# 136 tokens in the dense U phase in place of 144, with the other 56 of the dense V tokens by gathered rows in three classes

## The chip, the core and the metric

The kernel runs on one core of a Trainium2 chip. The metric is the device time in microseconds of one execution, a median over runs. Engines are named as in the profile: PE (TensorE), PEld (its weight loads), DVE (VectorE), ACT (ScalarE), POOL (GpSimd), SP (SyncE, which only issues transfers here).

## The reference

One decoder layer on 256 tokens with a model width of 2048: a hybrid attention mixer, a cross-attention into 256 memory tokens, and a PEER layer, each followed by a layer norm. The change touches the PEER layer alone. There each token and each of 8 heads picks the 16 best of 128 × 128 experts, so a token has 128 (expert, gate) pairs. An expert is one row of `peer_u` and one of `peer_v` (16,384 rows of 2048 floats, 8 KB each).

```python
u = exp_u[eidx]
v = exp_v[eidx]
a = jax.nn.gelu(jnp.einsum('td,thkd->thk', xb, u).astype(jnp.float32))
return jnp.einsum('thk,thkd->td', (gw * a).astype(dt), v)
```

## The kernel before, in words

The mixer and the cross-attention end at about 612 us. What follows is PEER, in two phases over the two tables, with the 256 tokens split into three groups.

**Dense U, dense V: tokens 0 to 143 (`NU = 144`).** In the U phase the whole of `peer_u` is streamed through SBUF in 128 chunks of 1 MB (128 experts each). For each chunk (`unit`, L1007) PE forms the products of its 128 experts with all 144 tokens: 16 f32 matmuls of 128 × 128 × 144, which the profile counts as 32 passes. ACT applies gelu (L1352, L1354), and DVE multiplies with the gate matrix (`chunk_gates`, L1955). The gate matrix is built in SBUF from one-hot products, four tokens at a time (`quad`, L1022, with one-hots by DVE, L1936 and L1939): the first `DENSE_Q = NU/4 = 36` quads are interleaved with chunks from chunk `CHOICE_S = 27` on, 12 of a chunk's 16 tiles for each quad. Ahead of that DVE is busy with the top-16 choice.

**Gathered U, dense V: tokens 144 to 191 (48 tokens, up to `ND = 192`).** Their 128 × 48 rows of `peer_u` are fetched by indirect DMA: one gather fetches 128 rows, 1 MB, into one of `BUFS = 3` row buffers, and DVE forms 128 dot products with the tokens' own rows (L1825). The tokens come in classes, `CLASSES = (32, 16)`: in a class of n tokens each partition holds one token's row, and the 128 partitions hold 128/n copies (pieces) of the n rows, so a class of n tokens takes n gathers. The tokens' rows lie in `hrow`, one tile for all classes. For each class POOL loads it anew from DRAM (`class_rows`, L636) with 128/n transfers, once the class before is used up. `FIRST = 48` gathers in all. Their gelu (at chunk `BGELU_AT`), a product by PE that brings pairs back to token order (at `TURN_AT`, L1044), and the last 12 quads (from `FINISH_AT`) follow late in the U phase.

**Gathered U and V: tokens 192 to 255 (`NS = 64`).** 64 gathers of `peer_u` rows (L677) and, after a gelu (at V chunk `WGELU_AT`), 64 of `peer_v` rows, which DVE adds up with their weights (L1831). They use the same buffers and one more load of `hrow` (two pieces of 64 rows, L675).

So 48 + 64 + 64 = 176 gathers of 1 MB go beside the 256 chunks of the stream.

**V phase.** `peer_v` is streamed in 128 chunks too. ACT rounds each chunk to a high part (L1397), DVE takes the rest (`split_low`, L1971), and PE adds 20 matmuls of 512 columns per chunk into PSUM (L1055 to L1068), for the 192 dense V tokens.

**What sets the order.** Each engine's program is written out, with semaphores between. SP streams the chunks in order; a transfer waits until the chunk that held its slot has been used (12 slots until the choice is done, then 6; in V 5, later 7). POOL issues the gathers in order: gather n waits until DVE has used gather n − 3. DVE decides how fast gathers go: its program takes them in fixed places, `gathers(upto)`, by three functions: 4 before the quads (`IN_CHOICE`), 28 by the end of the quads (`IN_QUADS`, `in_quads`), 76 by the end of the U phase (`IN_U`, `in_units`), and the other 100 in equal steps over V chunks 0 to 120 (`in_chunks`). DVE executes in order, so a gather that has not landed holds up what stands behind it. Three `ga` buffers lie between ACT's gelu and `chunk_gates`.

Of the kernel before, what the change touches and what calls it, by code (L numbers as in the profile page):

```python
# [21 lines left out]
P = 128  # L22
# [39 lines left out]
NS = T - ND  # L62
NU = 144
NB = ND - NU
PAIRS = PEER_H * TOPK
# [3 lines left out]
GATHERS = PAIRS * NS // P  # L69
CLASSES = (32, 16)  # L70
SETS = [PAIRS * tokens // P for tokens in CLASSES]
FIRST = sum(SETS)
PIECES = [P // tokens for tokens in CLASSES]
BUFS = 3
# [40 lines left out]
QUADS = ND // QUAD  # L115
CHOICE_S = 27
STEPS = 12
# [3 lines left out]

BGELU_AT, TURN_AT, FINISH_AT = 88, 91, 94
WGELU_AT = 44


IN_CHOICE, IN_QUADS, IN_U = 4, 28, 76
WGELU_ROW = FIRST + GATHERS
# [26 lines left out]
def first_set(c):  # L154

    return sum(SETS[:c])
# [68 lines left out]
def build(nc, a):  # L225
    with ExitStack() as ctx:
# [52 lines left out]
        with ExitStack() as c0:  # L279
            oh1 = sb("oh1", [P, HOTS, QUAD, P], c=c0)  # L280
            oh2 = sb("oh2", [P, HOTS, QUAD, P], c=c0)
            idxT = sb("idxT", [P, 3, T], c=c0)
            spread_w = sb("spread_w", [P, len(CLASSES), P], c=c0)
        with ExitStack() as c0:
# [80 lines left out]
        share = sb("share", [P, sum(PIECES)])  # L365
        take = sb("take", [P, NB])
        ga = sb("ga", [P, TEMPS, NU])
        sb("fill_back", [P, (3 * 160 + 16 * 160 + 2 * 32 - (3 * NU + 16 * NU + 2 * FIRST + sum(PIECES) + NB))])
        with ExitStack() as c2:
# [4 lines left out]

        SQUARES = [P, PEER_H, TOPK, TOPK]

        def weights(k):
# [200 lines left out]
        def _(pool):  # L578
# [71 lines left out]
            for n in range(FIRST):  # L650
                if n >= BUFS:
                    pool.wait_ge(row_used, n - BUFS + 1)
                if n == BUFS:
                    class_indices(1)
                    for half in range(2):
                        pool.dma_start(eidx[half * NS:(half + 1) * NS, :],
                                       eix[NS:P, half * GATHERS:(half + 1) * GATHERS]).then_inc(eidx_landed, 16)
# [6 lines left out]
                if n == SETS[0]:  # L664
                    pool.wait_ge(eidx_landed, 16 * sum(PIECES) + 32)
                if n == SETS[0] + BUFS - 1:
                    class_rows(1)
                pool.indirect_dma_start(rows[:, n % BUFS, :], None, a["peer_u"],  # L668
# [17 lines left out]
        def _(pe):  # L686
# [352 lines left out]
            for k in range(QUADS_S, CHUNKS):  # L1039
                if k == TURN_AT:  # L1040
                    pe.wait_ge(weighted_ready, 1)
                    for c, n in enumerate(CLASSES):
                        at = sum(CLASSES[:c])
                        last = pe.matmul(bank[2][:, at:at + n], spread_w[:, c, :], take[:, at:at + n], start=True, stop=True)  # L1044
                    last.then_inc(weights_psum, 1)
                if FINISH_AT <= k < FINISH_AT + QUADS - DENSE_Q:
                    quad(DENSE_Q + k - FINISH_AT)
                unit(k, (DENSE_Q * STEPS % KO if k == QUADS_S else 0, KO))
# [387 lines left out]
        def _(dve):  # L1436
# [371 lines left out]
            def gathered(n):  # L1808
                b, k = n % BUFS, (n - FIRST) % GATHERS
                if n == 0:  # L1810
                    dve.wait_ge(hrow_landed, 16 * PIECES[0])
                if n == SETS[0]:
                    dve.wait_ge(hrow_landed, 16 * sum(PIECES))
                if n == FIRST:
# [173 lines left out]
            for k in range(QUADS_S, CHUNKS):  # L1988
                if k == BGELU_AT + 1:
                    st.settle()  # L1990
                    dve.wait_ge(bpair_gelu, 1)
                    for c in range(len(CLASSES)):
                        e, s, shape = sum(PIECES[:c]), first_set(c), [P, PIECES[c], SETS[c]]
                        ins = dve.tensor_tensor(spread_w[:, c, :].rearrange("p (e f) -> p e f", e=PIECES[c]),
                                                share[:, e:e + PIECES[c]].unsqueeze(2).broadcast_to(shape),
                                                bpair[:, s:s + SETS[c]].unsqueeze(1).broadcast_to(shape), ALU.mult)
# [136 lines left out]
```

## Time and profile before

| | before |
|---|---|
| median of 3 runs | 1806.81 us (1802.96 to 1808.49) |
| the profiled execution | 1805.1 us, its span 1803.4 us |
| PE busy | 1750.6 us, 97% of the span |
| DVE busy | 1295.1 us, 72% |
| ACT, POOL busy | 647.4 us (36%), 409.4 us (23%) |
| moved by DMA | 579.68 MB, a mean of 321 GB/s |

PE's mean granted clock over the span is 0.994. Two shares in the page are averages over stages with different limits, and a busy PE is not one that sets the end: the slices and the busy time by stage say more. The choice lies from about 620 to 722 us, the quads from 726 to 861, the rest of the U phase up to 1181, the V phase from 1185 to 1774, and the last norm behind it. The DMA share is the mean busy share of the core's 16 DMA engines; it goes slightly above 1 where they are full.

### The profile page before, as it was taken

How to read it: one execution, taken by the hardware profiler on the slowest of the kernel's cores; microseconds unless marked ns; L12 is line 12 of the kernel's file. 1: busy time of each engine (PE TensorE's matmuls, PEld its weight loads, DVE VectorE, ACT ScalarE, POOL GpSimd, SP SyncE). 2: the span in 40 equal slices, each digit the busy share in tenths (PEclk: the TensorE clock that was granted, in tenths of full speed). 3: DMA queues.
4: the chain of work that ended last, by engine and by line, in shares of the span. 5: the costliest groups of instructions: out<-in, count | busy, mean ns of one | idle time of the engine just before them, and what ended most of it. 6: DMA issues, size and time to landing. Idle time of an engine off the chain costs nothing.

```text
span 1803.4 us, 25422 instructions
## 1 busy us (share of the span) xinstructions
PE 1750.6 (97%) x10428; PEld 1521.4 (84%) x10428; DVE 1295.1 (72%) x1823; ACT 647.4 (36%) x1033; POOL 409.4 (23%) x290
## 2 busy tenths in 40 slices
PE   7999999999999999999998999999999999999995
PEld 6888888888788999999998899977777777777773
DVE  6544555568584399899344474479999899999996
ACT  5434555444534101212000020044545554455441
POOL 1000123000000012111221211123334455555530
PEclk9999999999999999999999999999999999999998
DMA  9654433756335697999999999999999999999992
GB/s 353 244 177 176 150 139 119 297 192 227 128 142 228 229 367 281 375 386 389 358 388 421 383 420 418 421 355 412 421 422 421 421 421 421 420 420 415 421 375 103
DMA packets 81091, 579.68 MB, mean 321 GB/s; under 512 B 9568, under 2 KB 9632, under 8 KB 11728
## 3 DMA queue, kind: packets, MB, share of 16 engines
q1 hardware_dynamic: 52848, 374.37, 52.9%
q0 software_dynamic: 28128, 203.69, 28.0%
q8 instruction: 83, 1.36, 0.3%
q14 instruction: 32, 0.26, 0.0%
HBM read 573.73 MB, written 4.19 MB: 320 GB/s over the span
## 4 chain that ended last, share of the span: by engine, by line
PE 87%; DMA 7%; DVE 3%; ACT 1%; issue 1%; POOL 0%; SPq 0%; DVEq 0%; ACTq 0%
PE bank L1007 22%; PE bank L704 11%; PE bank L721 10%; PE bank L1055 6%; PE bank L1057 6%; PE bank L1065 6%; PE bank L1068 6%; PE bank L1066 6%; PE bank L706 6%; DMA slots<-in_stream 5%; PE bank L1022 2%; DMA hrow<-h_rows 1%; DMA rows<-in_peer_v,eidx 1%; PE bank L944 1%; DMA act_raw<-in_xT 1%
## 5 line engine op out<-in xcount | busy, mean ns | idle before, releaser
L1007 PE MATMUL bank<-h2T,slots 128*128 128x144 f32 x3744 | 470.7, 287 | 12.4 <-DMA slots<-in_stream 10.2
L1007 PEld LDWEIGHTS bank<-h2T,slots 128*128 128x128 f32 x3744 | 462.4, 190 | 14.9 <-ACT ga L1352 9.9
L704 PE MATMUL bank<-act_split,ring_hi 128*128 128x512 f32 x896 | 318.1, 399 | 10.3 <-DVE ring_lo L1456 10.0
L1445 DVE TENSOR_TENSOR ring_lo<-ring_raw,ring_hi 128x2048 fp32r<-128x2048 f32 x90 | 205.9, 2291 | 137.8 <-ACT ring_hi L1122 137.5
L1825 DVE SCALAR_TENSOR_TENSOR rows<-rows,hrow 128x2048 f32<-128x2048 f32 x112 | 256.0, 2285 | 56.3 <-DMA hrow<-h_rows 28.8
L706 PE MATMUL bank<-act_split,ring_lo 128*128 128x256 f32 x896 | 251.2, 280 | 0.0
L677 POOL DMA_INDIRECT rows<-in_peer_v,eidx x64 | 190.1, 2970 | 166.8 <-DVE hrow L1831 146.5
L704 PEld LDWEIGHTS bank<-act_split,ring_hi 128*128 128x128 f32 x896 | 169.0, 189 | 50.4 <-DVE act_split L1456 9.6
L1122 ACT CAST ring_hi<-ring_raw 128x2048 fp32r<-128x2048 f32 x90 | 171.9, 1910 | 92.9 <-PE bank L721 73.6
L677 POOL DMA_INDIRECT rows<-in_peer_u,eidx x64 | 104.5, 1633 | 295.2 <-DVE rows L1825 294.3
L706 PEld LDWEIGHTS bank<-act_split,ring_lo 128*128 128x128 f32 x896 | 170.0, 190 | 0.1
L721 PE MATMUL bank<-ring_hi,act_split 128*128 128x512 f32 x512 | 160.7, 393 | 0.0
L1831 DVE SCALAR_TENSOR_TENSOR hrow<-rows,wpair,hrow 128x2048 f32<-128x2048 f32 x63 | 148.0, 2349 | 11.9 <-DMA rows<-in_peer_v,eidx 10.9
L1068 PE MATMUL bank<-low_slots,w_split 128*128 128x512 f32 x384 | 151.0, 393 | 0.0
L1057 PE MATMUL bank<-low_slots,w_split 128*64 128x512 f32 x384 | 150.2, 391 | 0.0
L1352 ACT ACTIVATE ga<-bank 128x144 f32<-128x144 f32 (+13 forms) x101 | 27.7, 275 | 314.6 <-PE bank L1007 302.1
L721 PEld LDWEIGHTS bank<-ring_hi,act_split 128*128 128x128 f32 x512 | 96.9, 189 | 20.1
L668 POOL DMA_INDIRECT rows<-in_peer_u,eidx_b x48 | 49.4, 1030 | 225.0 <-DVE rows L1825 218.5
L721 PE MATMUL bank<-ring_lo,act_split 128*128 128x512 f32 x256 | 100.2, 391 | 0.0
L609 POOL TENSOR_SCALAR z<-z,rr 128x128 f32<-128x128 f32 (+1 forms) x48 | 35.9, 763 | 260.7 <-DVE rr L1575 256.7
L1397 ACT CAST high_a<-slots 128x2048 fp32r<-128x2048 f32 x33 | 62.9, 1907 | 70.9 <-PE bank L1057 49.8
L1955 DVE TENSOR_TENSOR w_back<-ga,w_back 128x144 f32<-128x144 f32 x64 | 19.4, 307 | 94.8 <-ACT ga L1352 94.8
(295 smaller groups left out, 2881.1 us busy)
## 6 DMA issues: line engine op xcount, KB each, us to landing
slots<-in_stream SPq DMA_DIRECT2D x213, 1024.0 KB, 12.8
ring_raw<-in_stream SPq DMA_DIRECT2D x91, 1024.0 KB, 4.8
grown<-in_stream SPq DMA_DIRECT2D x32, 1024.0 KB, 12.8
front_slots<-in_stream SPq DMA_DIRECT2D x7, 1024.0 KB, 15.7
w<-in_w SPq DMA_DIRECT2D x4, 1024.0 KB, 8.8
spill_slots<-in_stream SPq DMA_DIRECT2D x4, 1024.0 KB, 14.8
gb<-in_ln_g POOLq DMA_DIRECT2D x3, 1024.0 KB, 9.8
gb<-in_ln_b POOLq DMA_DIRECT2D x3, 1024.0 KB, 11.7
```

The lines of the kernel that those rows point to most:

```text
L677: pool.indirect_dma_start(rows[:, n % BUFS, :], None, table, bass.IndirectOffsetOnAxis(ap=eidx[:, k:k + 1], axis=0)).then_inc(row_landed[n ...
L704: pe.matmul(bank[n % 2][:, :], hi[:, k * P:(k + 1) * P], act_split[:, k].rearrange("p c t -> p (c t)"), start=(k == 0), stop=False, skip_g ...
L706: last = pe.matmul(bank[n % 2][:, 0:T], lo[:, k * P:(k + 1) * P], actT_hi[:, k, :], start=False, stop=(k == KO - 1), skip_group_check=True)
L721: last = pe.matmul(outs[t][:, :], act[x][:, k, t * P:(t + 1) * P], ring[w][:, r, j * 512:(j + 1) * 512], start=(q == 0 and j == 0 and n == 0),
L1007: last = pe.matmul(bank[(N_U + k) % 2][:, 0:NU], u_slot(k)[:, ko * P:(ko + 1) * P], h2T[:, ko, :], start=(ko == 0), stop=(ko == KO - 1))
L1055: pe.matmul(rest[:, :], w_split[:, c % RW, W_PAIR:W_PAIR + P], hi[:, cols], start=first, stop=False, skip_group_check=True)
L1057: return pe.matmul(rest[0:NS, :], w_split[:, c % RW, P:ND], lo[:, cols], start=False, stop=final, skip_group_check=True)
L1068: return pe.matmul(whole[:, :], w_split[:, c % RW, 0:P], lo[:, cols], start=False, stop=final, skip_group_check=True)
L1122: act.copy(ring_hi[:, r, :], ring_raw[:, r, :]).then_inc(hi_ready, 1)
L1445: dve.tensor_tensor(ring_lo[:, r, :], ring_raw[:, r, :], ring_hi[:, r, :].bitcast(F32), ALU.subtract).then_inc(lo_ready, 1)
L1825: ins = dve.scalar_tensor_tensor(out=rows[:, b, :], in0=rows[:, b, :], scalar=1.0, in1=hrow[:], op0=ALU.mult, op1=ALU.mult, accum_out=to)
L1831: ins = dve.scalar_tensor_tensor(out=hrow[:], in0=rows[:, b, :], scalar=wpair[:, k:k + 1], in1=hrow[:], op0=ALU.mult, op1=ALU.add)
```

## The change

Eight tokens (136 to 143) leave the first group for the second. Every U matmul has 136 columns in place of 144. The gathered U rows become three classes of 32, 16 and 8 tokens, 56 gathers in place of 48, and `hrow` is loaded once more, in 16 pieces of 8 rows. The index tile and the spread of the weights are made for a third class. The number of quads that are interleaved goes from 36 to 34, and 14 follow late in place of 12. `FIRST` becomes 56, and all counts of gathers go from 176 to 184. DVE's places: 4 before the quads, 32 by their end, 78 by the end of the U phase, and 106 over V chunks 0 to 120.

```diff
-NU = 144
+NU = 136
-CLASSES = (32, 16)
+CLASSES = (32, 16, 8)
-CHOICE_S = 27
+CHOICE_S = 28
-BGELU_AT, TURN_AT, FINISH_AT = 88, 91, 94
-WGELU_AT = 44
-IN_CHOICE, IN_QUADS, IN_U = 4, 28, 76
+BGELU_AT, TURN_AT, FINISH_AT = 94, 97, 99
+WGELU_AT = 48
+IN_CHOICE, IN_QUADS, IN_U = 4, 32, 78
...
                 if n == BUFS:
-                    class_indices(1)
+                    for c in range(1, len(CLASSES)):
+                        class_indices(c)
...
-                if n == SETS[0] + BUFS - 1:
-                    class_rows(1)
+                for c in range(1, len(CLASSES)):
+                    if n == first_set(c) + BUFS - 1:
+                        class_rows(c)
...
-                        last = pe.matmul(bank[2][:, at:at + n], spread_w[:, c, :], take[:, at:at + n], start=True, stop=True)
+                        last = pe.matmul(bank[2][:, at:at + n], spread_of(c), take[:, at:at + n], start=True, stop=True)
...
-                if n == SETS[0]:
-                    dve.wait_ge(hrow_landed, 16 * sum(PIECES))
+                for c in range(1, len(CLASSES)):
+                    if n == first_set(c):
+                        dve.wait_ge(hrow_landed, 16 * sum(PIECES[:c + 1]))
...
-                        ins = dve.tensor_tensor(spread_w[:, c, :].rearrange("p (e f) -> p e f", e=PIECES[c]),
+                        ins = dve.tensor_tensor(spread_of(c).rearrange("p (e f) -> p e f", e=PIECES[c]),
```

On POOL, in the U phase, the loads of `hrow` stand between the gathers (`rows`). Before, from the first gathers after the gates' load on:

```order
L668 DMA rows<-in_peer_u,eidx_b 128x2048 x28
L636 DMA hrow<-h_rows 16x2048 x8
L668 DMA rows<-in_peer_u,eidx_b 128x2048 x14
L677 DMA rows<-in_peer_u,eidx 128x2048 x2
L675 DMA hrow<-h_rows 64x2048 x2
```

And with the change:

```order
L675 DMA rows<-in_peer_u,eidx_b 128x2048 x28
L641 DMA hrow<-h_rows 16x2048 x8
L675 DMA rows<-in_peer_u,eidx_b 128x2048 x16
L641 DMA hrow<-h_rows 8x2048 x16
L675 DMA rows<-in_peer_u,eidx_b 128x2048 x6
L684 DMA rows<-in_peer_u,eidx 128x2048 x2
L682 DMA hrow<-h_rows 64x2048 x2
```

Eight more gathers stand there, and a third load with 16 issues lies 16 gathers behind the second.

On DVE, among the quads (`oh` are the one-hots, `w_front` the gate products, `bpair` the dot products of a gather). Before:

```order
L1948 TENSOR_TENSOR w_front<-bank,w_front 128x36x4
L1955 TENSOR_TENSOR w_front<-ga,w_front 128x48
L1825 SCALAR_TENSOR_TENSOR rows,bpair<-rows,hrow 128x2048
L1936 TENSOR_SCALAR oh<-iota_row,idxT 128x128 x4
L1939 TENSOR_TENSOR oh<-iota_row,idxT 128x512
L1948 TENSOR_TENSOR w_front<-bank,w_front 128x36x4
L1825 SCALAR_TENSOR_TENSOR rows,bpair<-rows,hrow 128x2048
L1936 TENSOR_SCALAR oh<-iota_row,idxT 128x128 x4
L1939 TENSOR_TENSOR oh<-iota_row,idxT 128x512
L1948 TENSOR_TENSOR w_front<-bank,w_front 128x37x4
L1955 TENSOR_TENSOR w_front<-ga,w_front 128x56
L1936 TENSOR_SCALAR oh<-iota_row,idxT 128x128 x4
```

And with the change:

```order
L1956 TENSOR_TENSOR w_front<-bank,w_front 128x36x4
L1963 TENSOR_TENSOR w_front<-ga,w_front 128x44
L1833 SCALAR_TENSOR_TENSOR rows,bpair<-rows,hrow 128x2048
L1944 TENSOR_SCALAR oh<-iota_row,idxT 128x128 x4
L1947 TENSOR_TENSOR oh<-iota_row,idxT 128x512
L1956 TENSOR_TENSOR w_front<-bank,w_front 128x37x4
L1963 TENSOR_TENSOR w_front<-ga,w_front 128x48
L1833 SCALAR_TENSOR_TENSOR rows,bpair<-rows,hrow 128x2048
L1944 TENSOR_SCALAR oh<-iota_row,idxT 128x128 x4
L1947 TENSOR_TENSOR oh<-iota_row,idxT 128x512
L1956 TENSOR_TENSOR w_front<-bank,w_front 128x37x4
L1833 SCALAR_TENSOR_TENSOR rows,bpair<-rows,hrow 128x2048
```

Before, every third quad has no gather behind it (24 gathers in 36 quads); with the change three quads in a row have one (28 in 34).

## Rows read from the trace of the kernel before

**Rows 1.** The page's 40 slices of the span.
```profile
PE   7999999999999999999998999999999999999995
...
PEclk9999999999999999999999999999999999999998
DMA  9654433756335697999999999999999999999992
GB/s 353 244 177 176 150 139 119 297 192 227 128 142 228 229 367 281 375 386 389 358 388 421 383 420 418 421 355 412 421 422 421 421 421 421 420 420 415 421 375 103
```

**Rows 2.** Busy us by stretch: PE, PEld, DVE, ACT, POOL; PEclk, DMA share, GB/s.
```profile
612.00:720.00 108.00, 107.57 (x883) 107.58 (x884) 99.12 (x448) 13.67 (x34) 16.41 (x24) 1.00 0.85 323
720.00:860.00 140.00, 140.00 (x1171) 140.00 (x1170) 124.76 (x289) 28.63 (x126) 23.71 (x26) 1.00 0.98 383
861.00:891.00 30.00, 30.00 (x247) 30.00 (x246) 11.79 (x19) 2.50 (x9) 3.75 (x4) 1.00 0.97 377
930.00:1037.00 107.00, 96.25 (x765) 94.02 (x765) 47.33 (x72) 6.80 (x24) 21.03 (x19) 1.00 1.01 405
1037.00:1165.00 128.00, 128.00 (x1056) 128.00 (x1055) 70.72 (x123) 16.47 (x54) 18.10 (x20) 1.00 1.01 420
1450.00:1600.00 150.00, 149.99 (x650) 114.56 (x649) 143.70 (x94) 74.72 (x99) 81.37 (x28) 1.00 1.01 420
```

**Rows 3.** The same view: a fill of slots, and two loads of hrow.
```profile
650.00:660.00 10.00, 10.00 (x84) 10.00 (x84) 9.86 (x9) 0.87 (x3) 0.00 (x0) 1.00 1.02 421
895.00:910.00 15.00, 15.00 (x125) 15.00 (x124) 0.00 (x0) 0.87 (x3) 0.99 (x1) 1.00 1.02 234
995.00:1015.00 20.00, 15.67 (x127) 15.30 (x126) 3.47 (x8) 1.29 (x5) 2.17 (x4) 1.00 1.01 335
```

**Rows 4.** PE's timeline, U phase: start, us, instructions, idle time before and its releaser.
```profile
913.06 23.79 PE L1007 MATMUL bank<-h2T,slots 128*128 128x144 f32 x192 [1.68 <-ACT ga L1352]
...
942.20 4.16 PE L1007 MATMUL bank<-h2T,slots 128*128 128x144 f32 x32 [0.80 <-DMA slots<-in_stream]
...
1157.83 23.32 PE L1007 MATMUL bank<-h2T,slots 128*128 128x144 f32 x189
```

**Rows 5.** The chain of waits from the choice into the quads: start, us, what.
```profile
619.84 101.92 PE bank L1007 x832
...
726.34 0.89 PE bank L1022 x8
727.23 2.94 PE bank L1007 x24
```

**Rows 6.** DMA from 722 to 861 us, the quads.
```profile
DMA packets 7370, 53.28 MB, mean 383 GB/s; under 512 B 848, under 2 KB 880, under 8 KB 880
```

**Rows 7.** DVE's groups from 722 to 861 us: a gather's product and its read-out.
```profile
L1825 DVE SCALAR_TENSOR_TENSOR rows<-rows,hrow 128x2048 f32<-128x2048 f32 x24 | 54.8, 2281 | 0.0
...
L1825 DVE DVE_READ_ACCUMULATOR rows<-rows,hrow 128x1 f32 x23 | 1.9, 81 | 0.0
```

**Rows 8.** POOL's timeline where the last V chunk has landed.
```profile
1752.48 0.59 POOL L680 DMA_DIRECT2D hend<-h_rows  x1 [12.51 <-DMA grown<-in_stream]
```

**Rows 9.** ACT's timeline, casts of V chunks 111 and 127 (the last).
```profile
1688.61 1.91 ACT L1397 CAST high_a<-slots 128x2048 fp32r<-128x2048 f32 x1 [2.26 <-PE bank L1057]
...
1762.28 1.90 ACT L1397 CAST high_b<-grown 128x2048 fp32r<-128x2048 f32 x1 [2.37 <-PE bank L1057]
```

**Rows 10.** DVE's groups from 1450 to 1600 us: a gather's product in V.
```profile
L1831 DVE SCALAR_TENSOR_TENSOR hrow<-rows,wpair,hrow 128x2048 f32<-128x2048 f32 x27 | 63.4, 2349 | 5.4 <-DMA rows<-in_peer_v,eidx 5.2
```

**Rows 11.** DVE's timeline: the first gather of the next class after each load.
```profile
910.10 2.29 DVE L1825 SCALAR_TENSOR_TENSOR rows<-rows,hrow 128x2048 f32<-128x2048 f32 x1 [17.65 <-DMA hrow<-h_rows]
...
1012.38 2.29 DVE L1825 SCALAR_TENSOR_TENSOR rows<-rows,hrow 128x2048 f32<-128x2048 f32 x1 [11.17 <-DMA hrow<-h_rows]
```

More of the change, by code:

```diff
@@ L282, in build @@
             idxT = sb("idxT", [P, 3, T], c=c0)
-            spread_w = sb("spread_w", [P, len(CLASSES), P], c=c0)
+            spread_w = sb("spread_w", [P, 2, P], c=c0)
         with ExitStack() as c0:
@@ L366, in build @@
         take = sb("take", [P, NB])
+        spread_more = sb("spread_more", [P, P])
         ga = sb("ga", [P, TEMPS, NU])
-        sb("fill_back", [P, (3 * 160 + 16 * 160 + 2 * 32 - (3 * NU + 16 * NU + 2 * FIRST + sum(PIECES) + NB))])
+        sb("fill_back", [P, (3 * 160 + 16 * 160 + 2 * 32 - (3 * NU + 16 * NU + 2 * FIRST + sum(PIECES) + NB + P))])
         with ExitStack() as c2:
@@ L375, in build, with spread_of @@
         SQUARES = [P, PEER_H, TOPK, TOPK]
+        def spread_of(c):
+            return spread_w[:, c, :] if c < 2 else spread_more[:]
         def weights(k):
```

## The prediction

> **What bounds the kernel now.** I read the page's slices first, then busy time by stage, then the chain of waits inside the U phase, then the ends of the two big phases. In the slices [rows 1] the reader is to see two lines that are full together: PE is at 9 nearly everywhere, and the DMA line is at 9 from slice 17 on, with 420 GB/s in the second half. The granted clock is 1.00 in every stage of [rows 2], the 2.4 GHz level, so no term here comes from the clock. By stage [rows 2], the U phase (its chain starts at 619.84 [rows 5], its last unit ends at 1181 [rows 4]) has PE full except between 891 and 1037, where it is idle 1.68 + 10.75 us [rows 2, 4], and the DMA share is 0.98 to 1.01 from 720 on. In the V phase PE is full and so is DMA (420 GB/s at a share of 1.01).
>
> Is 421 GB/s a ceiling or only what was asked for? From 650 to 660 us U chunks fill twelve free slots with nothing else on the queues, and 421 is what they get [rows 3]. So I take it as the ceiling: 1 MB, one chunk or one gather, costs 1.0486/0.421 = **2.49 us** of all DMA engines. In the U phase's middle it shows directly: PE does a chunk in 4.16 us and then waits 0.80 us for the next one [rows 4].
>
> The Trainium skill ("DMA: Bandwidth & Descriptors", Specifications) gives a fabric ceiling of 435 GB/s, higher than the 421 of the row; by 435 a chunk or a gather would cost 2.41 us, an estimate, and the changed V phase would fit beside PE as in rival 1. No stretch of this trace holds 435, and the rows above decide.
>
> **PE's part.** One U chunk is 32 passes. The chain has 832 passes of 144 columns in 101.92 us, 122.5 ns each, and 8 passes of 128 columns in 0.89 us, 111.3 ns each [rows 5]. Between them, 136 columns come to 116.9 ns: 3.74 us for a chunk in place of 3.92. Over 128 chunks PE loses 128 × 0.18 = 23 us of work. The 48 quads stay (34 + 14 in place of 36 + 12). This gain counts only where PE sets the end.
>
> **The DMA ledger.** Since DMA is full from 720 us until the last V chunk lands, I count what the change asks of it.
> - Eight more gathers of peer_u rows (56 in place of 48): 8 × 2.49 = **+19.9 us**.
> - One more load of hrow (8 tokens, 16 pieces): 1 MB, **+2.5**. Such a load also slows everything beside it. In the load of 16-row pieces 15 us run at 234 GB/s and so lose 15 × (1 − 234/421) = 6.7 us; in the load of 64-row pieces 20 us at 335 lose 4.1 [rows 3]. 8-row pieces are not shown. I take **+6.7**, the nearest row, with 4.1 below and twice 6.7 above.
> - Room that DMA had and that a faster PE can fill. From 722 to 861 it moved 53.28 MB [rows 6], which is 126.6 us at the ceiling, so 12.4 us were left. The new stretch is 34 quads: PE needs 34 × (0.89 + 24 × 0.1169) = 125.6 us. DVE was busy 124.76 us in 140 [rows 2] with 24 gathers of 2.28 + 0.08 [rows 7]; the rest is 68 us or 1.87 per quad, so it now needs 34 × 1.87 + 28 × 2.36 = 129.7 us. The 25.5 chunks and 28 gathers are 133 us at the ceiling, less what lies in the slots. So this stretch turns DMA-bound, ends about 855 and not 861, and its room is nearly used up: **−11** (bounds 0, if DVE waits for rows throughout, and −12.4).
> - From 861 to 891, before the load, the rate was 377 of 421 [rows 2]: **−3.1** (0 to −3.1).
> - The choice stage runs at 323 GB/s [rows 2] because slots and rows are full; one chunk more is consumed before the quads. I count 0, with −2.5 as bound.
>
> Sum for the landing of the last V chunk: 19.9 + 2.5 + 6.7 − 11 − 3.1 = **+15.0 us**.
>
> **The lead at the end.** The last V chunk landed at 1752.48 (POOL's next transfer was waiting for it) [rows 8], and ScalarE cast it at 1762.28 after waiting for PE [rows 9]: a lead of 9.8 us. The same casts give PE's pace in V, 16 chunks in 73.67 us, 4.60 us each. DMA needed (1 + 100/121) × 2.49 = 4.55 us per chunk, as 100 gathers were left for 121 chunks; now 106 are left, and it needs (1 + 106/121) × 2.49 = 4.67. So DMA goes from just under PE's pace to just over it, and the lead is what goes first. I credit **−9** of the 9.8 (bounds 0 and −9.8); a little stays because DVE, busy 143.70 of 150 us there [rows 2], gets six more operations of 2.35 us [rows 10] in the same order.
>
> **Waits that the change adds.** DVE now waits for hrow three times, after gathers 32, 48 and 56. Behind that wait on DVE stand the products of the next chunks (chunk_gates); ScalarE's gelu needs their three ga buffers, and PE needs the bank that gelu empties. Before, a wait of 17.65 us [rows 11] cost PE 1.68 us [rows 4]. With chunks shorter by 0.18 us it costs about 2.4, and the new load, whose POOL issues 16 pieces and not 8 ahead of the next gather, a few more. It lies where DMA is short: the slots fill meanwhile, and I cost it at nothing beside the ledger; without that cover it is 3 to 8 us. The wait of 11.17 us for the last load [rows 11] now begins 4 chunks ahead of the matmuls at TURN_AT, not 6 (93 to 97, before 85 to 91), which takes 7.5 us of margin from it; the same cover holds. The smaller h2T copies, the third spread_w product, and 16 tiny index transfers around 690 us (8 us of POOL while three rows lie ready) cost nothing.
>
> **Forecast.** 15.0 − 9 = +6 us on the profiled execution's 1805.1: 1811. The median of the runs shown is 1806.81, 1.7 higher, so **1813 us** on that scale. PE's 23 us come back as waiting for DMA, most of it in the U phase, which ends within some 5 us of 1181 as before. What a measurement tells from no change is about 0.3%, 5.4 us, so this is just beyond it.
>
> **Rivals.**
> 1. PE's gain is kept (the other side: faster). The U phase would keep 23 us, less 2 for the added wait, and V would cost nothing: 1806.8 − 21 = 1786. For it: from 1037 to 1165 PE never waits although DMA is full [rows 2]. Against: in that stretch it lives on chunks already in the slots, and the chunk-by-chunk waits before it [rows 4]. It decides if DMA can go beyond 421 by the 1.5% by which 4.67 exceeds 4.60 in V, and by more in U. Chance 0.11. By the 435 GB/s of the Trainium skill (the page and section named above) it could: an estimate from that figure is 4.52 us per V chunk.
> 2. The room is not used. If DVE, which stands at 129.7 against 125.6 for PE, waits for rows in the quads, or if 136 columns are no faster than 144 because the weight load sets the pace (against that: 128 columns pass in 111.3 ns with the same loads), the −11 and −3.1 go: 19.9 + 9.2 − 9 = +20, 1827. Chance 0.2.
> 3. The lead and the room cover all: each credit at its bound and the load at 4.1 gives 19.9 + 6.6 − 12.4 − 3.1 − 2.5 − 9.8 = −1.3, 1805.5, no measurable change. Chance 0.24.
> The forecast has 0.45.
>
> **How the numbers follow.** All costs at their upper bounds would give +35.8 (1843), which needs every one at once. The range goes from 1800, below rival 3 and into partly kept gains, to 1830, which holds rival 2; outside stay most of rival 1 and the far tail, about 2 in 10. The forecast's own range is 1807 to 1820, half of it within 5.4 us. Faster 0.14 (rival 1 and a little of 3), same 0.37 (most of 3, a third of the forecast), slower 0.49.
>
> **What would show it.** U passes near 117 ns; the quads' stretch at 415 GB/s or more and ending near 855; PE idle in the U phase up from 12 us to some 30 to 40, released by slots; a third slow stretch of DMA near gather 48; the end of U near 1176; in V, ScalarE's casts waiting for chunks and not for PE in the last third, the pace near 4.65 us, and the lead of 9.8 us gone. I am wrong if V keeps 4.60 us per chunk with DMA under 420, or if U ends more than 10 us earlier.

## The result, and the profile after

| | before | after |
|---|---|---|
| median of 5 runs each, in turn | 1806.81 us | 1826.83 us (1819.81 to 1828.18) |
| ratio, with its 95% interval | | 1.0107 [1.0091, 1.0124] |
| the profiled execution | 1805.1 us | 1828.18 us, its span 1826.5 us |

The changed kernel is 20 us slower. The profiled execution is the slowest of its five, and its U phase begins 1.6 us later than before (POOL's first load of `hrow` at 613.44 and not 611.81 us) for a reason that lies ahead of everything that was changed. Nothing below rests on these 1.6 us.

The page's slices after (to compare with [rows 1]):

```profile
PE   7999999999999999999987899999999999999995
...
PEclk9999999999999999999999999999999999999998
DMA  8654433755444797999999999999999999999993
GB/s 349 252 177 170 141 136 116 308 196 221 152 161 162 289 380 283 395 418 406 377 421 294 395 399 396 417 355 422 421 421 421 421 421 421 421 421 420 421 372 133
```

One slice stands out: slice 22 (from 959 to 1005 us) holds 294 GB/s, while the DMA line still reads 9, nine tenths busy or more. It is the new, third load of `hrow`. The slices of the load before it (from 867 us on, 377) and of the last load (395 and 399) show the same fault, weaker.

Each big phase in one row, first of the kernel before (from 720 us to the end of U, and from there to the cast of the last V chunk; the columns are busy us of PE, PEld, DVE, ACT and POOL, the granted clock, the DMA share and GB/s):

```profile
720.00:1181.10 461.10, 448.68 (x3673) 446.05 (x3671) 276.13 (x528) 60.45 (x234) 80.64 (x85) 1.00 1.00 396
1181.10:1762.30 581.20, 577.14 (x2501) 442.22 (x2500) 542.81 (x390) 291.54 (x380) 263.55 (x101) 1.00 1.00 411
```

The same of the changed kernel, and below them the quads, the third load, the last load, and a stretch of V:

```profile
720.00:1193.40 473.40, 433.31 (x3642) 427.58 (x3640) 280.09 (x535) 60.32 (x231) 89.70 (x103) 0.99 1.01 391
1193.40:1785.20 591.80, 584.02 (x2501) 440.89 (x2500) 556.15 (x402) 290.46 (x379) 300.55 (x107) 1.00 1.00 412
...
720.00:852.00 132.00, 124.89 (x1067) 122.99 (x1066) 124.43 (x275) 25.80 (x114) 26.00 (x29) 1.00 1.00 403
970.00:1005.00 35.00, 22.01 (x168) 21.12 (x166) 2.41 (x2) 1.14 (x4) 9.28 (x17) 0.95 1.02 255
...
1038.00:1058.00 20.00, 11.94 (x89) 11.43 (x88) 1.94 (x4) 0.99 (x4) 2.15 (x3) 0.88 1.02 315
...
1500.00:1740.00 240.00, 238.41 (x1024) 179.86 (x1023) 231.28 (x150) 118.15 (x156) 134.13 (x45) 1.00 1.01 421
```

From such a row comes a ledger: the time, less the bytes at the ceiling of 421 GB/s, is what DMA lost. Before, U has 461.1 us and 461.1 × 396/421 = 433.7 of bytes, so 27.4 lost. After, 473.4 us, 439.7 of bytes and 33.7 lost. So the U phase is 12.3 us longer, 6.0 by bytes and 6.3 by a lower rate, although its PE has 15 us less work (433.31 busy, before 448.68). V is 10.6 us longer (591.8, before 581.2).

The third load, in POOL's, DVE's and PE's timelines after (start, us, instructions, idle time before and its releaser; compare [rows 11] and [rows 4]):

```profile
970.20 8.27 POOL L641 DMA_DIRECT2D hrow<-h_rows  x16 [6.50 <-DVE rows L1833]
...
1002.89 2.29 DVE L1833 SCALAR_TENSOR_TENSOR rows<-rows,hrow 128x2048 f32<-128x2048 f32 x1 [31.38 <-DMA hrow<-h_rows]
...
1056.76 2.29 DVE L1833 SCALAR_TENSOR_TENSOR rows<-rows,hrow 128x2048 f32<-128x2048 f32 x1 [16.57 <-DMA hrow<-h_rows]
```

```profile
906.34 3.94 PE L1014 MATMUL bank<-h2T,slots 128*128 128x136 f32 x32 [1.03 <-DMA slots<-in_stream]
...
986.80 3.94 PE L1014 MATMUL bank<-h2T,slots 128*128 128x136 f32 x32 [3.56 <-DMA slots<-in_stream]
994.96 5.62 PE L1014 MATMUL bank<-h2T,slots 128*128 128x136 f32 x32 [4.22 <-DMA slots<-in_stream]
1005.83 23.95 PE L1014 MATMUL bank<-h2T,slots 128*128 128x136 f32 x192 [5.25 <-ACT ga L1359]
```

16 transfers of 8 rows each hold DVE for 31.38 us, where the 16-row load held it for 17.65 [rows 11]. Over 35 us DMA gives 255 GB/s, so 35 × (1 − 255/421) = **13.8 us** of all DMA engines are gone, for 1 MB. PE waits 3.56, 4.22 and 5.25 us, and one chunk takes 5.62 us where 3.94 is the rule for one that stands alone, with a granted clock of 0.95 over the stretch.

The DMA share stays full because it counts the time that packets take, and beside the load they take longer. The queue of the stream (its packets, their MB, and the time that they took as a share of 16 engines) from 925 to 960 us, ahead of the load, and from 970 to 1005, beside it:

```profile
q1 hardware_dynamic: 1277, 9.31, 63.8%
...
q1 hardware_dynamic: 909, 6.59, 75.5%
```

In each 35 us the 16 engines have 560 us of time. Ahead of the load a MB of the stream takes 560 × 0.638/9.31 = 38.4 us of it, beside the load 560 × 0.755/6.59 = 64.2. So beside the load the stream's own bytes take 1.67 times as much of the engines' time.

The shorter passes are seen in PE's timeline where it runs on, 512 of them (16 chunks) in 59.47 us, 3.72 for a chunk; and PE's waits for slots in the page's groups:

```profile
1133.95 59.47 PE L1014 MATMUL bank<-h2T,slots 128*128 128x136 f32 x512
```

```profile
L1014 PE MATMUL bank<-h2T,slots 128*128 128x136 f32 x3744 | 452.7, 281 | 32.6 <-DMA slots<-in_stream 25.6
```

The end of V after, POOL's transfer that waits for the last chunk, and ACT's casts (to compare with [rows 8, 9]):

```profile
1779.00 0.59 POOL L687 DMA_DIRECT2D hend<-h_rows  x1 [14.53 <-DMA grown<-in_stream]
```

```profile
1588.08 1.91 ACT L1404 CAST high_b<-grown 128x2048 fp32r<-128x2048 f32 x1 [2.36 <-PE bank L1064]
...
1705.56 1.91 ACT L1404 CAST high_c<-slots 128x2048 fp32r<-128x2048 f32 x1 [2.56 <-PE bank L1064]
...
1765.32 1.91 ACT L1404 CAST high_a<-slots 128x2048 fp32r<-128x2048 f32 x1 [2.26 <-PE bank L1064]
...
1785.24 1.90 ACT L1404 CAST high_b<-grown 128x2048 fp32r<-128x2048 f32 x1 [2.68 <-PE bank L1064]
```

The lead at the end is 1785.24 − 1779.00 = 6.2 us (before 9.8), and the casts there wait for PE, not for chunks. Their pace is uneven: 13 chunks in 59.76 us are 4.60 each, as before, and the last four took 4.98 each. Over the last third of V, from the cast of chunk 85 (at 1588.08 us, before at 1569.08) to that of the last, the 42 chunks take 197.16 us, **4.69 each**, where they took 193.20, 4.60 each.

That third in one row, before and after, and below it the chain of work that ended last in it (the share of each link in the time), before and after:

```profile
1569.08:1762.28 193.20, 193.11 (x840) 148.49 (x838) 182.44 (x119) 96.82 (x127) 93.53 (x34) 1.00 0.99 408
1588.08:1785.24 197.16, 195.50 (x840) 147.46 (x838) 188.99 (x122) 96.81 (x126) 99.68 (x37) 1.00 0.99 408
```

```profile
by line: PE bank L1068 20.2%; PE bank L1066 20.2%; PE bank L1065 20.0%; PE bank L1055 19.9%; PE bank L1057 19.9%
...
by line: DMA rows<-in_peer_v,eidx 63.6%; DVE hrow L1839 17.7%; DVE low_slots L1979 5.9%; DVE low_grown L1979 4.6%; issue 2.7%; PE bank L1072 1.2%; PE bank L1064 1.0%; PE bank L1062 1.0%; PE bank L1073 1.0%; PE bank L1075 0.9%; DVE w_split L
```

Before, one matmul of PE follows the other. After, the chain runs through the gathers: a gather lands, DVE uses its rows (`hrow`), and with that a buffer comes free for another gather. DVE is busy for 188.99 of 197.16 us, before 182.44 of 193.20, and waits for rows of `peer_v` in 6.9 of the rest. What stands behind such a wait on DVE, the low part of a chunk (`split_low`), comes late to PE, and PE late to the casts.

### The profile page after: what moved, and what is told of

Read it like the earlier page. It is cut to its first block, busy times and chain, and to the rows that moved or that the text cites. A ratio compares the mean times of both kernels' runs of the same rounds, so it can differ in the third digit from the quotient of the medians.

```text
span 1826.5 us, 25478 instructions
## 1 busy us (share of the span) xinstructions
PE 1742.3 (95%) x10430; PEld 1500.2 (82%) x10430; DVE 1311.1 (72%) x1839; ACT 646.3 (35%) x1031; POOL 466.7 (26%) x330
## 4 chain that ended last, share of the span: by engine, by line
PE 46%; DMA 28%; DVE 21%; issue 3%; ACT 1%; POOL 1%; SPq 0%; DVEq 0%; ACTq 0%
DMA rows<-in_peer_v,eidx 12%; PE bank L711 11%; PE bank L728 10%; PE bank L1014 9%; DMA slots<-in_stream 6%; PE bank L713 6%; DMA rows<-in_peer_u,eidx 5%; DVE rows L1833 4%; DVE hrow L1839 3%; DVE low_slots L1979 2%; DMA hrow<-h_rows 2%; DMA rows<-in_peer_u,eidx_b 2%; DVE oh L1944 1%; DVE low_grown L1979 1%; PE bank L1062 1%
## 5 line engine op out<-in xcount | busy, mean ns | idle before, releaser
L1014 PE MATMUL bank<-h2T,slots 128*128 128x136 f32 x3744 | 452.7, 281 | 32.6 <-DMA slots<-in_stream 25.6
L1014 PEld LDWEIGHTS bank<-h2T,slots 128*128 128x128 f32 x3744 | 444.2, 192 | 36.0 <-ACT ga L1359 18.2
L1833 DVE SCALAR_TENSOR_TENSOR rows<-rows,hrow 128x2048 f32<-128x2048 f32 x120 | 274.4, 2286 | 105.9 <-DMA hrow<-h_rows 63.8
L684 POOL DMA_INDIRECT rows<-in_peer_u,eidx x64 | 132.0, 2063 | 259.2 <-DVE rows L1833 255.8
L1359 ACT ACTIVATE ga<-bank 128x136 f32<-128x136 f32 (+12 forms) x100 | 26.9, 271 | 322.9 <-PE bank L1014 286.1
L675 POOL DMA_INDIRECT rows<-in_peer_u,eidx_b x56 | 62.3, 1112 | 234.7 <-DVE rows L1833 228.8
L1404 ACT CAST high_c<-slots 128x2048 fp32r<-128x2048 f32 x32 | 61.1, 1909 | 74.2 <-PE bank L1064 55.0
## 6 DMA issues: line engine op xcount, KB each, us to landing
grown<-in_stream SPq DMA_DIRECT2D x32, 1024.0 KB, 16.1
```

The lines of the kernel that those rows point to most:

```text
L684: pool.indirect_dma_start(rows[:, n % BUFS, :], None, table, bass.IndirectOffsetOnAxis(ap=eidx[:, k:k + 1], axis=0)).then_inc(row_landed[n ...
L1014: last = pe.matmul(bank[(N_U + k) % 2][:, 0:NU], u_slot(k)[:, ko * P:(ko + 1) * P], h2T[:, ko, :], start=(ko == 0), stop=(ko == KO - 1))
L1404: act.copy(split(m)[0], tile).then_inc(split_hi, 1)
L1833: ins = dve.scalar_tensor_tensor(out=rows[:, b, :], in0=rows[:, b, :], scalar=1.0, in1=hrow[:], op0=ALU.mult, op1=ALU.mult, accum_out=to)
```

## The experiments

All ratios are to the kernel before, run in turn on the same chip. "The changed kernel" has 1.0107. The diffs leave out, beside what "..." marks, changes of semaphore counts, of declarations and of filler that only follow from the edit.

**1. Without the third load,** and without DVE's wait for it. The third class is tokens 184 to 191 (not 136 to 143, as the expectation says); their rows are what is left out here.

```diff
-                    if n == first_set(c) + BUFS - 1:
+                    if c < 2 and n == first_set(c) + BUFS - 1:
                         class_rows(c)
...
-                        dve.wait_ge(hrow_landed, 16 * sum(PIECES[:c + 1]))
+                        dve.wait_ge(hrow_landed, 16 * sum(PIECES[:min(c, 1) + 1]))
```

> The changed kernel without the third load of hrow and without DVE's wait for it. Left out: the rows of tokens 136 to 143, so the dot products of the third class are formed with the rows of the second class and the output of those 8 tokens is another. All 56 gathers stay. Theory A (the load slows all DMA for 25 us at 218 GB/s, which costs 25 x (1 - 218/421) = 12 us, and where DMA sets the end that comes through whole): 1827 - 12 to 15 = 1812 to 1815 us, the end of U 12 us earlier, PE's idle time around gather 48 gone. Theory B (the load is covered by full slots; the eight gathers cost the time): only its 1 MB goes, 1827 - 2.5 = 1824. Theory C (what costs is that DVE stands for 31 us and PE behind it, not the DMA): U ends 12 us earlier too, but the DMA rate past 1060 us falls below 420 GB/s, as PE then is the limit.

Measured: 1805.64 us, ratio 0.9997 [0.9986, 1.0008]. The third load with DVE's wait is worth 1.1%, 20 us: all of the loss, and more than theory A gave. The whole U phase and the stretch in which the load lay before:

```profile
720.00:1171.70 451.70, 428.65 (x3629) 423.53 (x3626) 279.10 (x530) 60.59 (x231) 78.27 (x87) 0.99 1.01 406
...
970.00:1005.00 35.00, 30.83 (x262) 30.27 (x261) 13.24 (x19) 2.27 (x8) 4.69 (x5) 1.00 1.01 420
```

By the ledger U has 435.6 us of bytes and 16.1 lost. Against the changed kernel that is 4.1 us of bytes less (2.5 of them the load's own 1 MB) and 17.6 us less lost, 13.8 of them in the load's 35 us. Theory C, in which DVE's standing still and not DMA is what costs, isn't shown and isn't ruled out: most of the time regained lies in DMA's ledger, but no run here holds DVE while DMA runs free. Theory B falls.

**2. PE's gain alone, and its absence.** First the kernel before with 136 columns, then the changed kernel with 144.

```diff
-                    last = pe.matmul(bank[(N_U + k) % 2][:, 0:NU], u_slot(k)[:, ko * P:(ko + 1) * P], h2T[:, ko, :],
+                    last = pe.matmul(bank[(N_U + k) % 2][:, 0:NU - 8], u_slot(k)[:, ko * P:(ko + 1) * P], h2T[:, ko, 0:NU - 8],
```

> The kernel before with matmuls of 136 columns in the U phase; gathers, loads and everything else as before. Left out: the U products of tokens 136 to 143, whose columns keep what the bank held. Theory A (DMA sets the end; PE's 25 us of shorter passes only fill what room DMA has): 5 to 14 us of the 25 come through, 1793 to 1802, and PE waits for slots in the U phase where it did not. Theory R (PE sets the end, and the gain comes through): 1784. Theory N (the shorter passes bring nothing): 1807.

```diff
-        h2T = sb("h2T", [P, KO, NU])
+        h2T = sb("h2T", [P, KO, NU + 8])
...
-                    last = pe.matmul(bank[(N_U + k) % 2][:, 0:NU], u_slot(k)[:, ko * P:(ko + 1) * P], h2T[:, ko, :],
+                    last = pe.matmul(bank[(N_U + k) % 2][:, 0:NU + 8], u_slot(k)[:, ko * P:(ko + 1) * P], h2T[:, ko, :],
...
-                n = (P, NU - P)[t]
+                n = (P, NU + 8 - P)[t]
```

> The changed kernel with U matmuls of 144 columns as before (8 columns computed and not used), so PE's gain is taken away and the gathers and the third load stay. Theory A (DMA sets the end): 5 to 14 us slower than the changed kernel, 1832 to 1841. Theory R (PE's 25 us count in full also in the changed kernel): 1852. Theory N (136 columns bring nothing here): 1827.

Measured: 1799.63 us, 0.9967 [0.9955, 0.9979], and 1832.20 us, 1.0151 [1.0131, 1.0171]. So shorter passes give 0.33% (6 us) to the kernel before, and losing them costs the changed kernel 1.0151 − 1.0107 = 0.44% (8 us, with some 5 either way by the two intervals), of some 25 us of PE's work. Theory A both times: they count only as far as DMA has room.

**3. What makes the load slow?** First the same rows by one transfer for each class, whose source repeats them:

```diff
-                for e in range(PIECES[c]):
-                    pool.dma_start(hrow[e * n:(e + 1) * n, :], hdram[at:at + n, 1, :]).then_inc(hrow_landed, 16)
+                pool.dma_start(hrow[:], hdram[at:at + n, 1, :].unsqueeze(0).broadcast_to([PIECES[c], n, D])).then_inc(hrow_landed, 16)
```

> The changed kernel with each class's load of hrow as one transfer whose source repeats the class's rows (4, 8 and 16 times), in place of 4, 8 and 16 transfers of 32, 16 and 8 rows. Bytes, rows read and partitions written are the same. Theory P (many small transfers, each on few partitions, are what makes the load slow): both loads in the U phase run near 315 GB/s or more, and 5 to 15 us come back: 1812 to 1822. Theory H (the same few rows of DRAM read 8 and 16 times are what makes it slow): the rates stay at some 266 and 218 GB/s and the time at 1827; only POOL's 8 us of issuing go.

Measured: 1821.88 us (1819.68 to 1828.72), 1.0100 [1.0081, 1.0120]: no different in time from the changed kernel. The trace tells more. The second class (8 groups of 16 rows) and the third (16 groups of 8):

```profile
867.50:885.00 17.50, 17.50 (x153) 17.50 (x152) 0.00 (x0) 0.85 (x3) 0.00 (x0) 1.00 1.03 255
980.00:990.00 10.00, 6.06 (x53) 5.86 (x51) 0.00 (x0) 0.57 (x2) 0.00 (x0) 0.97 1.01 270
```

The third load is slow for 10 us in place of some 30 and loses 10 × (1 − 270/421) = 3.6 us. The second is no better than in pieces: 17.5 us at 255 lose 6.9, and in the kernel before it lost 6.7 [rows 3]. Neither theory gives that. Nor does the ledger give the time: some 10 us less are lost beside the third load, and by the ratios 1 us came back, with some 5 either way. So the loss beside the load isn't the whole account of its 20 us; what else it costs stays open.

Then other rows in the same pieces (left out: the rows of the second and third class, tokens 168 to 191):

```diff
-                    pool.dma_start(hrow[e * n:(e + 1) * n, :], hdram[at:at + n, 1, :]).then_inc(hrow_landed, 16)
+                    source = hdram[at:at + n, 1, :] if c == 0 else hdram[e * n:(e + 1) * n, 0, :]
+                    pool.dma_start(hrow[e * n:(e + 1) * n, :], source).then_inc(hrow_landed, 16)
```

> The changed kernel whose second and third load of hrow take 8 and 16 pieces as before, but each piece from other rows of DRAM (rows 0 to 127 once each, in place of the same 16 or 8 rows again and again). Left out: the rows of tokens 120 to 143 of the upper half's numbering that these two classes should hold, so their dot products are formed with other tokens' rows. Bytes, pieces and partitions are the same. Theory H (reading the same few rows again and again is slow): both loads run near 421 GB/s, DVE's waits for hrow fall from 31 and 16 us to under 10, and 14 + 6 us come back: 1806 to 1810 us. Theory P (pieces that write few partitions are slow): rates of 218 and 266 GB/s and 1827 us stay.

Measured: 1825.91 us, 1.0103 [1.0076, 1.0129], no gain. Its third load:

```profile
978.00:1003.00 25.00, 14.79 (x124) 14.24 (x122) 0.22 (x1) 0.57 (x2) 3.19 (x6) 0.98 1.01 233
```

It lasts some 30 us and loses about as much, so for pieces it doesn't matter that the same rows are read again: theory H falls there.

**4. Copied rows.** The rows of a class are written several times into DRAM while the DMA engines idle, and later fetched as one transfer of 128 different rows.

```diff
+        more = nc.dram_tensor("h2_more", (len(CLASSES) - 1, P, D), F32, kind="Internal").ap()
...
             pool.dma_start(hdram, hres[:]).then_inc(spilled, 16)
+            pool.wait_ge(spilled, 16)
+            for c in range(1, len(CLASSES)):
+                n, at = CLASSES[c], first_token(c)
+                pool.dma_start(more[c - 1].rearrange("(e n) d -> e n d", n=n),
+                               hdram[at:at + n, 1, :].unsqueeze(0).broadcast_to([PIECES[c], n, D])).then_inc(copied, 16)
...
+                if c:
+                    pool.wait_ge(copied, 16 * (len(CLASSES) - 1))
+                    pool.dma_start(hrow[:], more[c - 1]).then_inc(hrow_landed, 16)
+                    return
```

> The changed kernel, which right after the spill (at some 545 us, where the DMA engines go idle until 595) copies the rows of the second and third class 8 and 16 times into a DRAM tensor of 128 rows each, and loads hrow for them from there as one transfer of 128 different rows. Theory H (reading the same few rows again is slow): the two loads in the U phase run near 421 GB/s, 14 + 6 us come back, 1805 to 1809. Theory P (the pieces are what is slow): as with one transfer from the same rows, 1820 to 1822. A rival to both: the copies delay the stream ahead of the U phase, whose start (613 us) then goes later by what they take.

Measured: 1804.48 us, 0.9994 [0.9981, 1.0007]. Its second and third load, and DVE's waits for them:

```profile
859.60:871.00 11.40, 11.40 (x101) 11.40 (x100) 0.53 (x3) 0.85 (x3) 1.54 (x2) 1.00 1.02 425
963.40:974.00 10.60, 9.58 (x81) 9.29 (x81) 0.30 (x1) 0.85 (x3) 1.52 (x2) 1.00 1.02 421
```

```profile
871.14 2.29 DVE L1844 SCALAR_TENSOR_TENSOR rows<-rows,hrow 128x2048 f32<-128x2048 f32 x1 [8.67 <-DMA hrow<-h_more]
...
974.07 2.29 DVE L1844 SCALAR_TENSOR_TENSOR rows<-rows,hrow 128x2048 f32<-128x2048 f32 x1 [9.45 <-DMA hrow<-h_more]
```

No loss is left in either load, and the U phase doesn't start later: POOL's first load is at 610.35 us here and between 612.35 and 614.55 in the other kernels with copies, and in those without copies it is between 610.96 and 614.79. The same for the second class of the kernel before:

> The kernel before with the same copy for its second class (16 rows, 8 times) and one transfer from it. Theory H: the load's loss of 6 to 7 us goes, and where DMA sets the end in part of U, 3 to 7 us come through: 1800 to 1804. Theory P: 1804 to 1807.

Measured: 1799.99 us, 0.9965 [0.9951, 0.9978]. These two kernels are the change with clean class loads on both sides: 0.9994 − 0.9965 = 0.29%, **5 us slower**, with some 3 either way; with the copies 16 KB apart, measured below at 0.9976, it is 2. That is what the eight gathers and a clean third load cost net of PE's gain.

The run with copied rows had changed three things at once: the number of transfers, which rows are read, and how far apart they lie. The next two change the distance alone.

```diff
-        hdram = nc.dram_tensor("h2_rows", (P, TT, D), F32, kind="Internal").ap()
+        hdram = nc.dram_tensor("h2_rows", (TT, P, D), F32, kind="Internal").ap().rearrange("t p d -> p t d")
```

> The changed kernel with the DRAM tensor of the spilled rows laid out so that the rows of the upper 128 tokens lie one behind the other (8 KB apart) and not 16 KB apart, with the rows of the lower half between. The loads read the same rows in the same 8 and 16 pieces. Theory S (rows 16 KB apart are what is slow; it fits that other rows in pieces and one transfer of the same rows, both 16 KB apart, stayed slow, and that copied rows, 8 KB apart, did not): the three late loads run near 421 GB/s, 14 + 6 + 4 us come back, 1802 to 1808. Theory P+H (many pieces are slow, and so is one transfer that reads the same rows again; the distance is nothing): 218, 266 and 315 GB/s stay, 1820 to 1828.

Measured: 1827.29 us, 1.0109 [1.0092, 1.0125]; its third load ran at 228 GB/s between 980 and 1003 us.

```diff
-        more = nc.dram_tensor("h2_more", (len(CLASSES) - 1, P, D), F32, kind="Internal").ap()
+        more = nc.dram_tensor("h2_more", (len(CLASSES) - 1, P, 2, D), F32, kind="Internal").ap()[:, :, 0, :]
```

> The kernel with copied rows, but with the copies 16 KB apart in DRAM and not 8 KB: one transfer of 128 different rows, only the distance is changed. Theory S: the two loads fall to 240 to 270 GB/s for some 10 to 13 us, 10 to 14 us are lost again, 1815 to 1820. Theory P+H: 421 GB/s and 1804 stay.

Measured: 1802.95 us, 0.9976 [0.9967, 0.9985]; both loads at 423 and 419 GB/s. The distance makes no difference, and theory S falls.

**5. Different rows, other groups.** The copies for the second class lie as 8 groups of 16 with a gap; the third class comes in two transfers of 64.

```diff
+        more = [nc.dram_tensor("h2_more1", (8, 17, D), F32, kind="Internal").ap()[:, 0:16, :], nc.dram_tensor("h2_more2", (16, 8, D), F32, kind="Internal").ap()]
...
+                    if c == 1:
+                        pool.dma_start(hrow[:], more[0]).then_inc(hrow_landed, 16)
+                    for half in range(2 if c == 2 else 0):
+                        pool.dma_start(hrow[half * 64:(half + 1) * 64, :],
+                                       more[1][half * 8:(half + 1) * 8].rearrange("e n d -> (e n) d")).then_inc(hrow_landed, 16)
```

> The kernel with copied rows, with another shape of the two late class loads. The second class comes in one transfer of 128 different rows, but as 8 groups of 16 rows with a gap of one row between groups; the third comes in two transfers of 64 different rows, as the last load has, which reads the same 64 rows twice. Each load is read for itself. If repeating the rows is what is slow in a transfer of 128 rows: the second class runs at 421 GB/s (the one transfer of the same 16 rows ran at some 240 for 12 us and lost 7 us). If it is how a transfer falls into groups: it loses 5 to 8 us here too. If pieces of 64 rows are slow whatever they read: the third class loses 4 to 5 us as the last load does; if reading the 64 rows twice is what is slow there: none. The time: 1803 where both are fast, 1813 to 1816 where both are slow.

Measured: 1818.83 us, 1.0068 [1.0046, 1.0089], a little beyond what was expected for both being slow. The two loads:

```profile
867.50:885.00 17.50, 16.12 (x140) 15.92 (x138) 0.00 (x0) 0.85 (x3) 0.00 (x0) 1.00 1.02 239
980.00:990.00 10.00, 6.56 (x50) 6.39 (x49) 0.00 (x0) 0.57 (x2) 0.00 (x0) 0.85 1.02 251
```

128 different rows in 8 groups of 16 lose 17.5 × (1 − 239/421) = 7.6 us, as the repeated ones did (6.9); two transfers of 64 different rows lose 10 × (1 − 251/421) = 4.0, as the last load does (4.1 in the prediction's working). So it is **how a load is cut up**, and not that it reads rows again. For 16 groups of 8 in one transfer only repeated rows were run.

**6. More gathers in U.**

```diff
-IN_CHOICE, IN_QUADS, IN_U = 4, 32, 78
+IN_CHOICE, IN_QUADS, IN_U = 4, 32, 84
```

> The changed kernel with 84 gathers by the end of the U phase in place of 78, so V has 100 as in the kernel before. Theory A (DMA is full in both phases, and the sum counts): the end of U goes 10 to 15 us later, V gets 9 to 12 us shorter, and the time stays at 1824 to 1830. Theory V (the six gathers more are what costs in V, while U still has room): U's end within 4 us, 1815 to 1819. Theory W (what is moved into U lands behind DVE's waits): 1832 or more.

Measured: 1845.74 us, 1.0216 [1.0194, 1.0238]: theory W's number, but the time doesn't answer the question. POOL's timeline in V has a wait that no other kernel has: with gathers ahead of their places, one for `peer_v` stands for 28 us until the gelu at `WGELU_AT`, and DMA falls to 303 and 275 GB/s in the two stretches of 20 us from 1440 us on.

```profile
1448.10 3.01 POOL L684 DMA_INDIRECT rows<-in_peer_v,eidx  x1 [28.22 <-DVE hrow L1836]
```

The places would have to move together; that wasn't tried. For the last third of V the run does answer: with 100 gathers left in place of 106, its 42 chunks take 193.20 us again, 4.60 each. The pace there follows the number of gathers in every run: 4.60 us in all five kernels with 100 (this one, the kernel before, and experiments with that kernel), 4.68 to 4.70 in all nine with 106, whatever their loads and columns.

**7. A version that beats both kernels.** The kernel before, with copies for the second class and for the last load too, each one transfer of 128 rows:

```diff
+            pool.dma_start(more[len(CLASSES) - 1].rearrange("(e n) d -> e n d", n=NS),
+                           hdram[NS:P, 1, :].unsqueeze(0).broadcast_to([2, NS, D])).then_inc(copied, 16)
...
-                    for half in range(2):
-                        pool.dma_start(hrow[half * NS:(half + 1) * NS, :], hdram[NS:P, 1, :]).then_inc(hrow_landed, 16)
+                    pool.dma_start(hrow[:], more[len(CLASSES) - 1]).then_inc(hrow_landed, 16)
```

> The kernel before with copies for its second class and for the last load too (64 rows twice), each one transfer of 128 rows that lie together. The last load lost 4 us at 305 to 357 GB/s and held DVE for 11 us. If that comes through as the class's load did: 1794 to 1798 us. If U's tail has room for it (from 1037 on PE waits for nothing): 1798 to 1801.

Measured: 1796.52 us, **0.9951 [0.9938, 0.9963]**, 9 us faster than the kernel before by the ratio. Both loads run at full rate:

```profile
892.00:902.00 10.00, 10.00 (x84) 10.00 (x83) 0.58 (x3) 0.87 (x3) 1.54 (x2) 1.00 1.01 422
990.00:1000.00 10.00, 9.83 (x80) 9.64 (x80) 0.62 (x2) 0.87 (x3) 1.26 (x2) 1.00 1.01 415
```

## Why the prediction came out as it did

The time lay in the range, at its upper end, and 14 us above the forecast. That the range held it is in part luck: it lies outside the forecast's own 1807 to 1820, in the part that was kept for rival 2, whose mechanism did not come about. The reading that DMA sets the end held. One term of the sum was mis-sized beyond its stated bounds, the third load, and one within them, the lead. In the profiled executions the last V chunk landed 26.5 us later and not 15.0, and the lead gave 3.6 us and not 9.

- **The step that failed: the third load,** "I take +6.7, the nearest row, with 4.1 below and twice 6.7 above", with +2.5 for its bytes: 9.2 in all and 15.9 at most. Measured by leaving it out, with DVE's wait for it, it is 20 us. By the ledger 13.8 of that are DMA time lost beside the load, twice the nearest row; 2.5 are its bytes; the rest is spread over U, and how it arises stays open (experiment 3: with 10 us less lost there the time hardly moved). The two rows at hand pointed the other way from the choice that was made: from 64-row to 16-row pieces the loss had risen from 4.1 to 6.7, so for 8-row pieces more than 6.7 was to be expected.
- **The DMA ceiling of 421 GB/s** held: 421 over 240 us of V. The Trainium skill's fabric ceiling of 435 ("DMA: Bandwidth & Descriptors", Specifications) was reached in none of the long stretches read here.
- **PE's passes** came as worked out (3.72 us for a chunk, forecast 3.74). The gain counted for 6 to 8 us of some 25, so "only where PE sets the end" held, and rival 1 fell.
- **The room in the quads and behind them,** −11 and −3.1: without the third load U loses 11.3 us less than before (16.1 against 27.4), so most of this credit is real. In the changed kernel the stretch from 720 to 852 us runs at 403 GB/s and loses 5.6 us, where 12.4 were lost before. The first 20 us, at 334 GB/s, hold 4.1 of the 5.6, and from 740 us on the rate is 416, the forecast 415. PE waits there for DVE's one-hots, some 6 us, and not for DMA. (The prediction's 68 us over 36 quads are 1.89 us for each and not 1.87, so DVE's need comes to 130.4 us and not 129.7, which changes nothing.) Rival 2 gives 1827, the measured number, but by a mechanism that isn't there: the room was used, and 136 columns are faster.
- **The lead,** credited with 9 of 9.8 us, gave 3.6. The pace in V's last third came as forecast, 4.69 us for 4.65, but not by the way that was forecast: the casts wait for PE, PE for DVE, and DVE for gathers, while the chunks land in time. So the shortage came through the gathers, and the chunks kept most of their lead. An estimate of what V then costs is 6 × 2.49 − 3.6 = 11.3 us, with the prediction's price of a gather; V grew by 10.6.
- **The eight gathers less the lead.** The forecast without the load's 9.2 is 19.9 − 14.1 − 9 = −3. The runs with clean class loads on both sides say +2 to +5, the third load's 2.5 for its bytes included, and without the third load it is −0.5: a few us off, as the lead is.
- **The added wait,** "I cost it at nothing beside the ledger; without that cover it is 3 to 8 us": PE waited 13 us around it. The cover was the slots, and they ran empty, because the load that holds DVE also starves the stream. What of the 20 us is the one and what the other can't be parted here, since a fast load takes away both; the ledger puts 13.8 with DMA.
- **The end of U** was forecast near 1176 and came at 1193; without the third load it came at 1171.7.

Why pieces are slow is shown in part: it is the cut, and beside the third load a MB of the stream took 1.67 times as much of the engines' time as ahead of it. In the Trainium skill ("DMA: Bandwidth & Descriptors", Rules for kernel authors) an outermost dimension of fewer than 16 confines a transfer to at most that many engines. The losses fit this where the two cuts differ in it: one transfer of 8 groups lost twice what one of 16 groups lost (6.9 and 7.6 against 3.6), and pieces of 8 rows twice what pieces of 16 rows lost (13.8 against 6.7). No view here shows which engines moved a load. And 16-row pieces lost 6.7 and two of 64 rows 4.0, though by that rule these use all 16 engines; so here the measurement goes beyond it, and what else is at work stays open. The same section's advice for bandwidth, 128 partitions and at least 1 MiB in one transfer, is kept by the only form that lost nothing; the transfers of 8 and 16 groups keep it too, and lost 3.6 to 7.6 us.

## What to carry to other kernels

Where DMA is the bound, price a transfer by what it takes from everything beside it, not by its bytes: read the rate of all traffic while it is in flight. A buffer that is filled in small pieces in the middle of a saturated stream can cost eight times its bytes (20 us for 2.5 here); fetch it in one transfer of 128 rows that isn't cut into groups, and prepare its source earlier, while the DMA engines idle. A lead on one stream covers nothing that comes through another: here the chunks were early and the gathers beside them late. And when the nearest row is a step on a trend, follow the trend past it, above all where it sets a bound.

## What the runs showed of the hardware

- 1 MB into 128 partitions beside a full stream, by its cut (DMA time lost beyond the bytes): one transfer of 128 rows 0; 16 groups of 8 in one transfer 3.6 us; two transfers of 64 rows 4.0 to 5.0; 8 groups of 16 in one transfer 6.9 and 7.6; 8 transfers of 16 rows 5.9 to 6.8; 16 transfers of 8 rows 11.9 to 13.8. In all of the slow ones the DMA share still read 1.01 to 1.03, so a full share says nothing about the rate: the share is time, and a MB of the stream took 64.2 us of the engines' time beside the third load and 38.4 ahead of it.
- Reading the same DRAM rows again or different ones made little difference beside the cut where both were run (16 pieces of 8 rows, one transfer of 8 groups, two of 64 rows), nor did rows 16 KB apart in place of 8.
- Two copies of 1 MB from DRAM to DRAM, issued at some 545 us, ahead of a stretch in which the DMA engines idle, cost no measurable time.
- Around the third load PE was idle 3.56 and 4.22 us between chunks; the granted clock, 1.00 (the 2.4 GHz level) in long stretches, then was 0.95 over 970 to 1005 us and 0.88 over the last load, with 0.50, the 1.2 GHz level, from 1055 to 1060 us, behind waits of PE for slots of 2.50 and 4.54 us.
- With 106 gathers beside 121 V chunks the pace of V's last third was 4.68 to 4.70 us for a chunk in nine kernels, with 100 it was PE's own 4.60 in five.
